# Spreading the first cast of the feed-forward weights over two tiles

## What was changed

Of the 34 blocks of a layer, the 11 with b % 3 == 2 are read in f32 and cast both in the layer's first tile and in its second, and are written back to wffnb in the second tile and no longer in the first. The other 23 are cast and written back in the first tile, as before. From the third tile on all blocks are read in bf16. The list `f_kept` holds the blocks that are written back; its waits move with it.

```diff
         f_kept, m_kept = {}, {}
         for blocks, kept, n_ring in ((fblocks, f_kept, NWF), (mblocks, m_kept, NWM)):
             count = [0] * n_ring
-            for i, (s, _) in enumerate(blocks):
-                if s % NT == 0:
+            for i, (s, b) in enumerate(blocks):
+                if s % NT == (1 if kept is f_kept and b % 3 == 2 else 0):
                     count[i % n_ring] += 1
                     kept[i] = 16 * count[i % n_ring]
...
                 p, b = fblocks[i]
                 row, n, _ = ffn_blocks(p)[b]
                 dst, (sem, _) = fw(p, b)
-                src = (wffnb_d if i not in f_kept else wffn_d)[p // NT, row, :, 0:n]
+                src = (wffn_d if i in f_kept or p % NT == 0 else wffnb_d)[p // NT, row, :, 0:n]
                 if i - NWF in f_kept:
                     pool.wait_ge(wF_kept[i % NWF], f_kept[i - NWF])
                 pool.dma_start(out=dst[:, 0:n], in_=src).then_inc(sem, 16)
```

## What the kernel has to compute

```python
for layer in range(DEPTH):
    j = layer // 2
    h = rmsnorm(x, mix_norm[layer])
    if layer % 2 == 0:
        p = h @ w_in_even[j]
        ...
        x = x + jnp.concatenate([a_out, b_out], axis=-1) @ w_out_even[j]
    else:
        p = h @ w_in_odd[j]
        ...
        x = x + jnp.concatenate([c_out, d_out], axis=-1) @ w_out_odd[j]
    h = rmsnorm(x, ffn_norm[layer])
    x = x + swiglu(h, ffn_gate[layer], ffn_up[layer], ffn_down[layer])
return rmsnorm(x, final_norm)

def swiglu(h, w_gate, w_up, w_down):
    return (jax.nn.silu(h @ w_gate) * (h @ w_up)) @ w_down
```

## Where the time went without the edit

| | |
|---|---|
| median of 3 runs | 3365.93 us (3353.09, 3365.93, 3501.57) |
| profiled execution, its own time | 3347.55 us |
| its span on the slowest core | 3346.0 us |
| spans of the 8 cores | 3333.4 to 3346.0 us |
| TensorE matmuls busy | 3106.8 us (93%) |
| VectorE, ScalarE, GpSimd busy | 52%, 40%, 14% |
| chain of work that ended last | TensorE 77%, DMA 8%, VectorE 6%, issue 5% |
| feed-forward load, f32 cast | 64 of 512 KB, median 13.6 us to landing |
| feed-forward load, bf16 | 448 of 512 KB, median 4.4 us to landing |
| feed-forward write-back | 64 of 512 KB, median 12.0 us to landing |

### Profiler output for the unedited kernel

One profiled execution on the slowest core, in us unless ns is written; L12 is line 12 of the kernel. 1 busy time (PEld: TensorE's weight loads), 2 busy tenths in 40 slices (PEclk: granted clock), 3 DMA queues, 4 the chain that ended last, 5 costly groups with the idle time before them and its releaser, 6 DMA issues.

```text
span 3346.0 us, 51774 instructions; the slowest of 8 cores (3333.4 to 3346.0 us)
## 1 busy us (share of the span) xinstructions
PE 3106.8 (93%) x15342; PEld 1469.8 (44%) x15641; DVE 1726.5 (52%) x3007; ACT 1335.0 (40%) x2206; POOL 475.5 (14%) x870
## 2 busy tenths in 40 slices
PE   6698999999999999999898999999999999999987
PEld 2343444444444444444354454444444545445433
DVE  4653645556464545444535637457355473662642
ACT  4541434434343434234333444345334443443421
POOL 1010111111111111111111110111111111111000
PEclk9799999999999999999899999999999999999989
DMA  9799655464646466696899553544555555445233
GB/s 220 189 240 242 202 183 188 157 203 139 229 139 223 139 212 166 205 238 208 208 226 245 191 177 126 178 150 132 182 161 186 182 170 168 126 141 173 90 114 120
DMA packets 200825, 599.55 MB, mean 179 GB/s; under 512 B 22256, under 2 KB 30704, under 8 KB 200560
## 3 DMA queue, kind: packets, MB, share of 16 engines
q0 software_dynamic: 119712, 434.39, 44.7%
q1 hardware_dynamic: 80848, 161.82, 15.1%
HBM read 558.61 MB, written 87.82 MB: 193 GB/s over the span
## 4 chain that ended last, share of the span: by engine, by line
PE 77%; DMA 8%; DVE 6%; issue 5%; ACT 3%; DVEq 0%; SPq 0%; POOL 0%; ACTq 0%; POOLq 0%; another core or an unknown queue 0%
PE ps L702 77%; DMA sb_wM<-wmix 2%; DMA sb_wF<-wffn 2%; DMA sb_wM<-wmixb 2%; DMA sb_xn<-x 1%; ACT sb_arena L1001 1%; DMA wffnb<-sb_wF 1%; DVE sb_arena L1211 1%; DVE sb_xr L1211 1%; DVE sb_acc L1211 1%; DVE sb_hTF L1219 1%; ACT sb_sq L1001 1%; ACT L1001 0%; DVE sb_arena L1514 0%; ACT sb_acc L1001 0%
## 5 line engine op out<-in xcount | busy, mean ns | idle before, releaser
L702 PE MATMUL ps<-sb_hTF,sb_wF 128*128 128x512 bf16 x5485 | 1249.4, 382 | 25.1 <-DVE sb_hTF L1219 9.0
L702 PEld LDWEIGHTS ps<-sb_hTF,sb_wF 128*128 128x128 bf16 x5632 | 547.8, 98 | 679.6 <-issue 52.2
L702 PE MATMUL ps<-sb_act,sb_wF 128*128 128x512 bf16 x2772 | 658.9, 383 | 21.0 <-DMA sb_wF<-wffn 12.8
L1211 DVE TENSOR_TENSOR sb_act<-sb_gb,ps 128x512 bf16<-128x512 bf16 x352 | 240.8, 686 | 692.3 <-PE ps L702 583.3
L1001 ACT ACTIVATE sb_arena<-ps 128x512 bf16<-128x512 f32 (+4 forms) x624 | 342.3, 573 | 449.2 <-PE ps L702 387.7
L1584 POOL DMA_DIRECT2D sb_wF<-wffnb x476 | 252.4, 530 | 1548.4 <-PE ps L702 1490.5
L702 PE MATMUL ps<-sb_hTm,sb_wM 128*128 128x512 bf16 x1873 | 428.6, 383 | 16.6 <-DMA sb_wM<-wmix 5.3
L702 PEld LDWEIGHTS ps<-sb_act,sb_wF 128*128 128x128 bf16 x2816 | 273.8, 98 | 338.1 <-issue 29.7
L1001 ACT ACTIVATE sb_gb<-ps 128x512 bf16<-128x512 f32 x352 | 208.5, 596 | 506.0 <-PE ps L702 500.8
L1001 ACT ACT_TABLE_LOAD x156 | 200.1, 1283 | 512.9 <-PE ps L702 450.8
L1211 DVE TENSOR_TENSOR sb_arena<-sb_arena 128x512 f32<-128x512 f32 (+4 forms) x546 | 332.0, 617 | 107.1 <-ACT sb_arena L1001 77.9
(11 more groups left out here) (89 smaller groups left out, 1854.3 us busy)
## 6 DMA issues: line engine op xcount, KB each, us to landing
sb_wF<-wffnb POOLq DMA_DIRECT2D x448, 512.0 KB, 4.4
sb_wM<-wmixb POOLq DMA_DIRECT2D x252, 512.0 KB, 4.8
sb_xn<-x SPq DMA_DIRECT2D x128, 256.0 KB, 5.6
sb_wF<-wffn POOLq DMA_DIRECT2D x64, 512.0 KB, 13.6
wffnb<-sb_wF SPq DMA_DIRECT2D x64, 512.0 KB, 12.0
sb_xn<-mid SPq DMA_DIRECT2D x128, 256.0 KB, 6.3
sb_wM<-wmix POOLq DMA_DIRECT2D x36, 512.0 KB, 11.8
wmixb<-sb_wM SPq DMA_DIRECT2D x36, 512.0 KB, 9.5
```

Of the source, the lines that this page charges most:

```text
L702: return pe.matmul(out, lhsT=lhsT, rhs=rhs, start=st, stop=sp, skip_group_check=True)
L1211: return dve.tensor_tensor(out=out, in0=in0, in1=in1, op=op)
```

## Timing with the edit

The edit hardly moved the run time (-0.39%).

The changed kernel takes 3347.28 us, the median of 16 runs; against the kernel before, run on the same chip, the ratio is 0.9961, 95% interval 0.9946 to 0.9976. Some executions of either kernel are disturbed and up to 17% longer; the ratio leaves those out and compares 3337.0 to 3350.1 us after (10 runs) with 3349.1 to 3365.9 us before (7 runs). The means of these are 3344.6 and 3357.7 us: 13 us less, a gain that is small and clear of no change.

The account below looks back on a forecast made before the run. TensorE was taken to set the pace nearly everywhere, the DMA engines in each layer's first feed-forward tile. 15 + 3 - 4 = 14 us off runs of some 3353 to 3366 us gave 3346 us, range 3328 to 3368 us.

Parts of the forecast that it names:

- What bounds the kernel there: Whole run: TensorE sets the pace nearly everywhere; in each layer's first feed-forward tile the DMA engines do, share 1.03 and 1.02.
- The gain: First tile of each layer: eleven stores fewer, 1.64 us each, free 18 us of saturated DMA; 15 us off the path.
- The part that was to come from the clock: Layer 0, 235 to 355 us: granted clock 0.94 in the second stretch costs about 4 us, most of it to be regained.
- The second mechanism of the gain: First tiles: GpSimd, which waits for those stores before it refills a buffer, can also load earlier; no separate size.
- The added work: Second tile: eleven stores and eleven f32 loads in place of bf16, 38 us a layer; 4 us of new waits, both layers.
- The price of a cast: Second tile: a cast load costs twice a bf16 load's 1.80 us; with its store, a moved block adds 3.4 us.
- The mixer weights: Mixer weight loads share the DMA engines; perhaps 3 us off their 27.9 us of waits.
- The sum and the chances: Whole run: 14 us off; faster by over 2% 0.02, within 2% 0.96, slower by over 2% 0.02.
- The strongest rival: Second tile's cast loads come in bursts, saturate the engines, cost 18 us, half the gain lost: 3368 us; no chance of its own.

## Looking back

### Why the prediction was right in its sum and wrong in its parts

The main cause of the outcome is that the bytes of 11 write-backs left the first tile of each layer, where the DMA engines were busy throughout (a share of 1.02 to 1.03). With writes of the same bytes put back there, from a buffer that nobody refills, the kernel took 1.0033 of the time of before (interval 1.0013 to 1.0053) where the change had 0.9961; with all of GpSimd's waits put back and 1/32 of the bytes, it kept 0.9968. What failed in the prediction is where it put the added work, and its price.

- **What bounds the kernel there.** The prediction said that DMA engines set the pace in the first tiles and TensorE elsewhere. That held: the change moved 12.5 us in the first tiles and less than 0.1 us in the layer-0 stretches behind them, up to the sixth tile.
- **The gain.** It took 15 us off the waits and the clock of the first tiles, and argued from 1.64 us for a store, 18 us a layer. The bytes were the right cause. The size was close, if anything too small: 22 write-backs in the first tiles cost 21 us by the stretches (13.0 to 13.7 in layer 0's down projection, 7.7 to 7.8 in layer 1's gate and up) and 19 to 24 us by the ratios, whose intervals are 4 to 7 us to either side. The part that was to come from the clock did not come: from 295 to 355 us it was 0.93 before and after, as the mean of eight cores.
- **The second mechanism of the gain**, that GpSimd waits for fewer write-backs and can load earlier, was given no price of its own. With all the waits put back, but few bytes, the two stretches lost 2.1 of 12.5 us, so the number of waits is worth little. The length of the waits goes with the bytes, and with the stretch: as the mean of eight cores GpSimd stood behind write-backs for 132 us before, 84 us after, 100 us with the waits put back and 153 us with the bytes put back, and layer 0's first down stretch took 97.4, 92.1, 92.9 and 105.1 us. So loading earlier may be how the bytes' gain reaches TensorE; no run separates it from faster loads.
- **The added work** is where the prediction failed. It said "what is added falls in the second tile", and charged 4 us in both layers for new waits in that tile's down projection. That projection has no wait in layer 0: its 176 matmuls ran in one go of 38.35 us, at a DMA share of 0.86 around it (0.95 was estimated), as this row of the kernel after shows:

```profile
468.88 38.35 PE L703 MATMUL ps<-sb_act,sb_wF 128*128 128x512 bf16 x176
```

  Instead the work cost time in the first tile. Two of the eleven casts, blocks 2 and 5, are fetched ahead by the ring of six buffers in the first tile, the very place that the change was to relieve. With the added half of the change alone, all 34 write-backs staying in the first tile, that tile's down stretch in layer 0 took 105.8 us instead of 97.4 us, 8.4 us more, and that of layer 1 took 2.5 us more, while the ratio was 1.0017 (1.0006 to 1.0028), 6 us. So the cost was 11 us by the stretches and 2 to 9 us by the ratio, which takes in the 4 us; that in layer 0 it fell in the first tile is plain, for the second tile's stretches stayed at 98.3 and 81.0 us. In the changed kernel GpSimd's issues show it (start us, us, what, idle time before):

```profile
327.82 0.53 POOL L1585 DMA_DIRECT2D sb_wF<-wffn  x1 [17.27 <-DMA wffnb<-sb_wF]
330.32 1.25 POOL L1585 DMA_DIRECT2D sb_wF<-wffnb  x2 [1.97 <-DMA wffnb<-sb_wF]
331.56 0.55 POOL L1585 DMA_DIRECT2D sb_wF<-wffn  x1
332.08 1.07 POOL L1594 DMA_DIRECT2D sb_wM<-wmixb  x2
```

- **The price of a cast.** It was estimated at twice the 1.80 us of a bf16 load, so 1.8 us more for each moved block. The loads' queue grew by 65 us for 22 blocks as the mean of eight cores, 3.0 us each. The 1.80 us was a mean over all loads, casts among them, and the 3.0 us is what a cast added as this kernel loads the engines, so neither is the price of a load by itself.
- **The mixer weights.** It took 3 us off their waits. They rose: for bf16 blocks from 28.3 to 32.6 us as the mean of eight cores over the run. The part of it that the early casts make is seen from 270 to 365 us, where they stand ahead of those blocks in GpSimd's order: the mean there went from 1.3 to 2.8 us, and with the two early casts exchanged for later blocks it was 0.1 us, and the down stretch fell from 92.1 to 88.8 us. The rest of the rise, in layer 1, was not taken apart.
- **The sum and the chances.** 14 us were forecast and 13 us measured, 0.39%, with an interval that leaves no change out. The sum came out partly by luck, because two numbers that were each too small met: the gain was put at 18 us (15 for the casts' waits and the clock, 3 for the mixer weights) where 19 to 24 were measured, and the cost at 4, in the wrong tile, where 6 to 11 were. The chances, 0.96 on a time within 2%, came true but said little: they did not tell a small gain, which the sum forecast, from none.
- **The strongest rival**, that the second tile's casts saturate the engines again and take the gain away, was wrong about the tile. In layer 0's second tile a share of 0.86 had no wait behind it.

### What to carry to other kernels

Moving transfers out of a stretch where the DMA engines are full can pay even when nobody waits for the transfers themselves: here about 1 us for each write-back of 512 KB. Where such bytes are put back as a test, the waits that are left grow too (69 us against 42 us here), so look at them before calling the waits harmless. When work is moved to the next tile, count how far the prefetch ring runs ahead: with a ring of six, the first six loads of the "next" tile are still in this one. A DMA share of 0.86 behind a ring that runs six blocks ahead cost TensorE nothing, while at 1.02 the bytes put back came through as waits and as a lower clock (0.88 against 0.93, the mean of eight cores).

### What the runs showed that was not expected

The clock gave nothing back where the waits did. TensorE's waits in layer 0's first tile, on the slowest cores, before and after:

```profile
PE ps L702 <- DMA sb_wF<-wffn: 12.8, 7, 4.2
...
PE ps L703 <- DMA sb_wF<-wffn: 7.2, 2, 5.5
```

They fell from 12.8 to 7.2 us, but came in two waits where there had been seven, and the longest grew. The granted clock of 295 to 355 us stayed at 0.93 of full speed as the mean of eight cores (0.91 to 0.97 on single cores, before as after). In the kernel with the write-backs' bytes put back it was 0.88 there, 0.86 on the slowest core, which had waits of 4.03 and 7.52 us. The rows show what TensorE did before the clock fell; why it falls is not told by them.
